# Loading a neighbour-attention bias between the weight loads, in eight groups per tile and half, and starting the global heads earlier

## The edit

The bias is stored as one block of 256 values for each head and tile, instead of 384 shared by both tiles. It is loaded by 32 loads of 64 partitions x 4 rows, in place of 16 of 6 rows, 2.0 MB in place of 1.5 MB. Eight of them are issued ahead of each of the fourth to seventh weight loads of the layer, behind the wait for the slot. The side step of the first global queries moves ahead of that of the second keys, the needs of the global pairs follow, and the plan gives cut 2 twelve turns instead of eight and the next 32 units 54 instead of 58.

```diff
-                            T.eng.wait_ge(bias_in, 16 * 2 * NH)
+                            T.eng.wait_ge(bias_in, 16 * 4 * NH)
...
-        def nbias_rows(h):
-
-            o = (h % 4) * 384
-            return qkt[:, 5120 + o:5120 + o + 384] if h < 4 else big[:, 4 * S4 + o:4 * S4 + o + 384]
-
         def nbias(h, t):
 
-            return nbias_rows(h)[:, 128 - 128 * t:384 - 128 * t]
+            o = (h % 4) * 512 + t * SEQ
+            return qkt[:, 5120 + o:5120 + o + SEQ] if h < 4 else big[:, 4 * S4 + o:4 * S4 + o + SEQ]
...
-        def bias_load(sp):
+        def bias_load(sp, n):
...
             rpb = io["na_rpb_2"]
-            for h in range(NH):
-                for r in range(2):
-                    off = h * 465 + (r + 4) * 31 - 63 + 15
-                    src = bass.AP(tensor=rpb.tensor, offset=off, ap=[[1, 64], [31, 6], [1, 64]])
-                    sp.dma_start(nbias_rows(h)[64 * r:64 * r + 64, :].rearrange("p (a b) -> p a b", a=6), src).then_inc(bias_in, 16)
+            h0, t, r = 4 * (n // 4), n // 2 % 2, n % 2
+            for h in range(h0, h0 + 4):
+                off = h * 465 + (r - 2 * t - 1 + 7) * 31 - 63 + 15
+                src = bass.AP(tensor=rpb.tensor, offset=off, ap=[[1, 64], [31, 4], [1, 64]])
+                sp.dma_start(nbias(h, t)[64 * r:64 * r + 64, :].rearrange("p (a b) -> p a b", a=4), src).then_inc(bias_in, 16)
...
         for n, j in enumerate(jg):
-            j["needs"] = [("A", ("A", "2.1", "side", 2 if n < 4 else 3))]
+            j["needs"] = [("A", ("A", "2.1", "side", (0, 1, 2, 3)[n // 2] if n < 4 else 3)), ("A", ("A", "2.1", "side", 1 if n < 4 else 3))]
...
-        odd_steps = ([o_side(0, 0), o_side(1, 0), o_side(2, 1), o_side(3, 1)] + jg + [o_side(4, 2), o_side(6, 3), o_side(7, 3)] + jn[0:4]
+        odd_steps = ([o_side(0, 0), o_side(2, 1), o_side(1, 0), o_side(3, 1)] + jg + [o_side(4, 2), o_side(6, 3), o_side(7, 3)] + jn[0:4]
...
-              [(16, 0), (8, 8), (32, 58), (8, 18), (8, 0)],
+              [(16, 0), (8, 12), (32, 54), (8, 18), (8, 0)],
...
                 if u >= SLOTS:
                     sp.wait_ge(tensor_done, done("T", "slot", u - SLOTS))
+                if 0 <= u - first_slot["2.1 in"] - SLOTS < 4:
+                    bias_load(sp, 2 * (u - first_slot["2.1 in"] - SLOTS))
+                    bias_load(sp, 2 * (u - first_slot["2.1 in"] - SLOTS) + 1)
                 sp.dma_start(view(wslot[:, u % SLOTS, :]), src).then_inc(slot_full[u % SLOTS], 16)
-                if u == first_slot["2.1 in"] + SLOTS - 1:
-                    bias_load(sp)
```

## The program it belongs to

```python
def second_block(...):
    for l in range(DEPTH):
        hl = modulate(x_lat, norm_g[l, 0], mod_l[0], mod_l[1])
        hc = modulate(x_ctx, norm_g[l, 0], mod_c[0], mod_c[1])
        if l % 2 == 0:
            mix_c, mix_l = even_mixer(...)
        else:
            mix_c, mix_l = odd_mixer(hc, hl, odd_w_in[o], gqa_qk_g[o], na_qk_g[o], na_rpb[o], rope, need_ctx)
        x_lat = x_lat + mod_l[2] * (mix_l @ w_out[l])
        x_lat = x_lat + mod_l[5] * conv_ffn(...)
# na_rpb: (1, 8 heads, 15 row distances, 31 column distances)
```

## Baseline

| what | value |
|---|---|
| median of three runs | 2051.12 us (2048.15 to 2051.81) |
| the profiled execution | 2048.15 us, span 2046.3 us |
| TensorE busy | 1831.9 us, 90% of the span |
| GpSimd busy | 936.1 us, 46% |
| ScalarE busy | 882.4 us, 43% |
| VectorE busy | 722.3 us, 35% |
| high part of one half (ScalarE, L327) | 1045 ns mean |
| low part of one half (GpSimd, L334) | 2381 ns mean |
| TensorE busy from 1670 to 1770 us of the span | 81.95 of 100 us |

### Its profile

The page is one execution under the profiler, slowest core; times in us unless marked ns, Lnnn a source line. Parts: engine busy times, 40 slices in busy tenths (PEclk is TensorE's granted clock), DMA queues, the critical chain, the costliest instruction groups (busy, mean ns, idle before and its releaser), DMA issues.

```text
span 2046.3 us, 25880 instructions
## 1 busy us (share of the span) xinstructions
PE 1831.9 (90%) x10175; PEld 1474.9 (72%) x10175; DVE 722.3 (35%) x1595; ACT 882.4 (43%) x1541; POOL 936.1 (46%) x408
## 2 busy tenths in 40 slices
PE   2898999989779989799888999999999798879998
PEld 2666887776568878687554577888878676659986
DVE  2344232125432322446256524344301442334431
ACT  3454543435544434342324534344422354445653
POOL 2643665855336658243203023444434151136876
PEclk9999999989879999798875898999999899989999
DMA  4433898443239984231100021333222331125654
GB/s 164 146 104 124 289 304 301 165 133 125 83 115 308 300 286 165 63 103 62 62 1 1 1 79 53 95 103 98 88 93 93 93 112 33 42 83 145 186 165 144
DMA packets 257259, 261.37 MB, mean 128 GB/s; under 512 B 11107, under 2 KB 201667, under 8 KB 250867
## 3 DMA queue, kind: packets, MB, share of 16 engines
q1 hardware_dynamic: 256019, 255.10, 39.7%
q10 hardware_dynamic: 1120, 4.63, 0.6%
HBM read 258.66 MB, written 1.05 MB: 127 GB/s over the span
## 4 chain that ended last, share of the span: by engine, by line
PE 77%; DVE 8%; ACT 6%; DMA 4%; issue 3%; SPq 1%; POOL 1%; DVEq 0%; ACTq 0%
PE bank L340 21%; PE bank L341 20%; PE bank L342 20%; PE bank L1287 2%; PE bank L646 2%; ACT weights_high L327 2%; PE bank L954 2%; ACT work L1068 2%; PE bank L395 2%; DMA weights<-in_ffn_w_down 2%; PE bank L669 1%; PE bank L926 1%; PE bank L1636 1%; DVE normed_features_low L424 1%; PE bank L978 1%
## 5 line engine op out<-in xcount | busy, mean ns | idle before, releaser
L334 POOL TENSOR_TENSOR weights_low<-weights,weights_high 128x1024 fp32r<-128x1024 f32 (+1 forms) x388 | 917.6, 2381 | 998.8 <-ACT weights_high L327 998.7
L327 ACT ACTIVATE weights_high<-weights 128x1024 fp32r<-128x1024 f32 (+1 forms) x388 | 400.6, 1045 | 486.7 <-PE bank L342 143.8
L340 PE MATMUL bank<-normed_features_high,weights_high 128*128 128x256 f32 (+1 forms) x1408 | 447.8, 318 | 8.8 <-DVE normed_features_low L424 8.7
L341 PE MATMUL bank<-normed_features_high,weights_low 128*128 128x256 f32 (+1 forms) x1408 | 439.7, 312 | 0.0
L342 PE MATMUL bank<-normed_features_low,weights_high 128*128 128x256 f32 (+1 forms) x1408 | 439.5, 312 | 0.0
L340 PEld LDWEIGHTS bank<-normed_features_high,weights_high 128*128 128x128 f32 x1408 | 271.3, 193 | 67.5 <-issue 34.5
L340 PE MATMUL bank<-weights_high,normed_features_high 128*128 128x512 f32 (+4 forms) x752 | 292.8, 389 | 24.3 <-DVE normed_features_low L424 8.6
L342 PEld LDWEIGHTS bank<-normed_features_low,weights_high 128*128 128x128 f32 x1408 | 271.8, 193 | 13.8
L341 PEld LDWEIGHTS bank<-normed_features_high,weights_low 128*128 128x128 f32 x1408 | 272.0, 193 | 13.5
L342 PE MATMUL bank<-weights_low,normed_features_high 128*128 128x512 f32 (+4 forms) x752 | 277.6, 369 | 0.0
L341 PE MATMUL bank<-weights_high,normed_features_low 128*128 128x512 f32 (+4 forms) x752 | 277.5, 369 | 0.0
(11 more groups left out here) (276 smaller groups left out, 2047.3 us busy)
## 6 DMA issues: line engine op xcount, KB each, us to landing
work<-in_ada_w SPq DMA_DIRECT2D x48, 1024.0 KB, 8.0
weights<-in_ffn_w_up SPq DMA_DIRECT2D x44, 1024.0 KB, 6.3
weights<-in_ffn_up SPq DMA_DIRECT2D x44, 1024.0 KB, 6.0
weights<-in_ffn_w_down SPq DMA_DIRECT2D x20, 1024.0 KB, 5.1
weights<-in_ffn_down SPq DMA_DIRECT2D x20, 1024.0 KB, 5.0
weights<-in_diff_w_qkv SPq DMA_DIRECT2D x12, 1024.0 KB, 5.1
weights<-in_hyb_w_in SPq DMA_DIRECT2D x11, 1024.0 KB, 5.3
weights<-in_odd_w_in SPq DMA_DIRECT2D x9, 1024.0 KB, 5.2
```

The lines of the kernel that those rows point to most:

```text
L327: A.eng.activation(high(whigh[:, m % HIGHS, :]), raw(wslot[:, u % SLOTS, :]), ACT.Copy).then_inc(scalar_done, A.one(("A", "high", m)))
L334: G.eng.tensor_tensor(raw(wlow[:, u % SLOTS, :]), raw(wslot[:, u % SLOTS, :]), high(whigh[:, m % HIGHS, :]).bitcast(F32), ALU.subtract).th ...
L340: T.eng.matmul(out_, lh, rh, start=first, stop=False)
L341: T.eng.matmul(out_, ll, rh, start=False, stop=False)
```

## A guess before measuring

The prediction took TensorE as nearly saturated, needing only landed and split weights. Late weights cost 3 to 6 us, minus 1 for earlier global heads, with a little for clock: plus 4 us, 2055 us, range 2049 to 2062 us.

## On the chip

Run time went up by 1.1%.

The kernel takes 2073.36 us after the change (median of four runs, 2070.48 to 2076.16) against 2051.47 us before: a ratio of 1.0109, interval 1.0089 to 1.0129, or 21.9 us slower. The direction was forecast, the size was not: the time lies outside the range of 2049 to 2062 us.

A forecast was written before the change was run, and what follows sets the result against it.

The forecast's parts named there:

- The direction: Whole kernel: slower by 4 us; chances 0.45 slower, 0.40 within 0.2%, 0.15 faster.
- moving the bias loads could gain nothing: Issuing queue before the change: sixteen bias loads take 15.9 us, then it idles until 1640.51 us, so they cost nothing.
- eight loads of four rows: Issuing queue ahead of each of four weight loads: estimated 4.6 to 7 us, 5.6 likely.
- the first weight load would slip by about 6 us: First weight load behind bias loads: about 6 us late, less slack, giving 2 to 4 us of stall at cut 2.
- 3.8 us of slack: Cut 2's first half: ready at about 1649.1 us, 3.8 us before TensorE's use at 1652.95 us.
- the second and third late loads: Next two weight loads: slip further since the queue is never idle; cut 3 ends about 3 to 6 us late.
- the fourth group of bias loads: Eight bias loads ahead of the last of four weight loads: counted in the issue order, with no separate term in the sum.
- starting the global heads earlier: Stretch where TensorE idles 18 of 100 us: about 1.3 of 19 steps move out, worth about 1 us.
- the clock would add a little: TensorE after the stalls: a lower clock adds a little to the sum, with no separate figure.

## Review

### Why the prediction missed: right on the queue, wrong on how far a late load reaches

The main cause: the bias loads stand ahead of four weight loads in one queue, and each of those then lands at least 7 us later than its slot would allow. ScalarE, which rounds the weights well before TensorE reads them, then stands idle in its program order for 6.5 to 10.6 us before three of the four late loads, and TensorE waits for what stands behind. With the new order and plan kept and all 32 bias loads issued early, where the queue is idle, the mixer's stretch (from the transposes of its norm to those of the next) takes 221.7 us, against 222.1 us before and 241.2 us after; each of these is read from one profile. With the old order and plan kept and the loads ahead of the weights it takes 238.5 us. So the place of the loads accounts for 16.4 of the 19.1 us (15.4 of 21.9 us by the medians of whole runs); the rest appears only where late loads and the new order come together, and the new order and plan show no cost by themselves.

- **That moving the bias loads could gain nothing, because the queue was idle where they stood: right.** Even 32 of them show no cost there, as just said.
- **That eight loads of four rows would hold the queue for 5.6 us, 7 at most: right for three groups.** They took 5.2 us; the third took 8.0.
- **That the first weight load would slip by about 6 us: too small.** The landing was taken as 5.2 us, as before, with little added. For the four loads issued right behind eight bias loads it was 7.3, 9.0, 8.4 and 8.8 us. ScalarE started on the first late load at 1654.11 us, 12.6 us after its slot came free, where it had been 5.2 us: a slip of 7.5 us. With the bias loads issued behind the weights, the first of these landed in 5.1 us and the next, which had eight bias loads ahead of it, in 8.4 us.
- **That 3.8 us of slack would take up part of it: a row was misread.** The product at 1652.95 us before the change was taken for the first of cut 2. It follows the first side step, at 1652.59 us; the six products ahead of that step, from 1651.23 us on, are cut 2's already (cut 1 is 48 products, from 1640.32 us, 0.23 us apart). The slack was 1651.2 - 1649.1 = 2.1 us. A slip of 7.5 less 2.1 makes 5.4 us, and the stall at cut 2 measured 5.3 us, where 2 to 4 were forecast.
- **That the second and third late loads would make cut 3 end 3 to 6 us late, and that nothing more was to come: the step that failed.** The delay was counted only where TensorE needs the weights, and what ScalarE does behind a late load was put at nothing. ScalarE rounds each half four halves before TensorE reads it, and in the same program stand the squares for the norms of the heads. Behind the fifth load (cut 2's second) it stood 6.5 us with cut 1's squares next, and TensorE waited 6.25 us for those heads (with all bias loads early a wait of 4.2 us stood at the same place, from the new order). Behind the seventh load (cut 4's) it stood 10.5 us with cut 2's squares and the first exponentials next, and TensorE waited 10.1 us.
- **That the fourth group of bias loads was given no price: wrong, and worth half of the loss in the new order.** With only this group ahead of its weight load, and the others early, the stretch took 232.0 us, 10.3 more than with all early. TensorE first used those weights 33 us after they landed; before the change they also landed 25 us ahead of their use. Slack at the consumer said nothing. With only the first three groups ahead, the stretch took 232.7 us, 11.0 more. All this is in the new order: with the old one and all groups ahead of the weights, TensorE waited 2.4 us behind the seventh load's rounding and 0.6 us before the second pair.
- **That starting the global heads earlier was worth 1 us: not found.** The order and plan alone moved the stretch by -0.4 us, too little to tell from one profile of each. They made a wait of 4.2 us for the heads of cut 1, which was made good later, and with late weights they cost: 241.2 against 238.5 us.
- **That the clock would add a little: it did, behind each of the three stalls.** After the 5.3 us of the first, the products from 1658.23 to 1663.35 us start 0.43 us apart; after the 6.25 us of the second, the products from 1672.34 to about 1677 us start 0.43 us apart, and the granted clock from 1671.6 to 1677 us is 0.50, the lower of its two levels (1.2 of 2.4 GHz); at 1.00 they are 0.23 us apart. After the 10.1 us of the third it is 0.50 from 1697 to 1701 us. Stage windows before the change show 1.00 from 1651 to 1670 us. Over the whole stretch it came to little: TensorE is busy 186.4 us in place of 184.1.

The table by windows, after the change (us, busy time of each engine, then the granted clock, the DMA share and GB/s), bears the last point:

```profile
1657.00:1665.00 8.00, 7.36 (x22) 5.87 (x22) 0.77 (x2) 2.03 (x3) 4.15 (x3) 0.57 0.86 196
1671.60:1677.00 5.40, 5.40 (x15) 4.43 (x16) 0.00 (x0) 1.75 (x3) 2.89 (x2) 0.50 0.02 2
```

The three waits make 21.7 us, while the stretch grew by 19.1 us, of which 16.8 us are idle time of TensorE (54.8 in place of 38.0 us) and 2.3 us busy time. Part of the waits is set off in the steps behind, where its waits for the turned probabilities (L926) fall from 20.4 to 17.2 us in the stretch. They are 17.2 us with all bias loads early too, so that part belongs to the new order and plan.

That up to half of the loss is a matter of order in ScalarE's program, not of weights that TensorE lacked, was tested by itself. With all bias loads left where the change put them, and ScalarE rounding three halves ahead in place of four, so that the norms of cuts 1 and 2 come before the late roundings, the stretch fell from 241.2 to 231.6 us. How much of these 9.6 us a later rounding would gain with the bias loads early, where TensorE has a wait of 4.2 us at the second side step, stays open. The stretch does not fall further because the exponentials of the first pair still stand behind the rounding of the seventh load, and TensorE waits 7.3 us for them, while its first stall was 7.6 us.

The Trainium skill says in "Perfetto Trace Analysis", section "Tensor Engine Instruction (MATMUL, LD_WEIGHTS)", that ScalarE, VectorE and GpSimd take their instructions in strict order. The trace agrees: ScalarE idle for 10.5 us, with squares behind whose products had ended. The Trainium skill says in "DMA: Bandwidth & Descriptors", section "Queues, rings and completion order", that each DMA engine consumes the descriptors of one queue in ring order. The landings after the change agree with that, 7.3 to 9.0 us right behind bias loads against 5.2 us before. How the extra time splits over the engines was not tried.

### What to carry to other kernels

Price a late transfer at the first engine that waits for it in its program order, not at the engine that needs the data: list what stands behind that wait. Here weights that TensorE used 33 us later cost 10 us by being 9 us late. Put transfers that nothing waits for yet where their queue is idle, and not between a freed slot and its refill: against the idle place, the 32 loads cost 19.5 us of the stretch ahead of the refills and 6.1 us right behind them.

### What was not expected of the hardware

The fourth to ninth weight loads of this layer, 1 MB each, land 5.0 to 5.3 us after their issue in the kernel before and with all bias loads early, and such a load lands 7.1 to 9.7 us after its issue, in six profiles, when eight loads of 64 KB in runs of 256 bytes were issued right ahead of it. A load of 64 partitions x 4 such runs takes 5.2 / 8 = 0.65 us to issue, one of 6 runs took 0.87 to 1.12 us on average (6.93 and 8.94 us for eight), and a weight load 0.37 us when nothing is ahead of it but 0.60 to 1.49 us behind eight bias loads. The number of runs does not explain this alone: the shortest issue of a load of 6 runs was 0.63 us, and single loads of 4 runs took up to 2.4 us.
